# Slot lists by one-hot products, accumulating scatters into memory and a ring of two expert weight buffers, in a hybrid decoder layer

## The chip, the cores and the metric

The kernel runs on one core of one Trainium2 chip. The metric is the device time of one launch in microseconds (us), of which the median of a few runs is given. Five engines run side by side, each through its own instructions in order: TensorE (PE; its weight loads are shown as PEld), VectorE (DVE), ScalarE (ACT), GpSimd (POOL) and SyncE (SP). SP, ACT and POOL also issue transfers (DMA). Engines wait for each other through semaphores only.

## What is computed

The layer takes 1024 prompt tokens and 64 sample tokens (8 sequences of 8) of width 1024. The change touches its second half only, the output projection and the mixture of experts:

```python
h = x + jnp.einsum("btc,cd->btd", jnp.concatenate([o_da, o_hg], axis=-1), w_out)
y = h + _hier_moe(_rms(h, norm2_w), w_rg, b_rg, w_re, b_re, w_gate, w_up, w_down)
...
g_idx = jnp.argmax(g_logit, axis=-1)                      # one of 4 groups
top_v, top_i = lax.top_k(e_sel, TOP_K_INNER)              # 2 of its 4 experts
w_pair = jax.nn.softmax(top_v, axis=-1) * g_w
h = jax.nn.silu(jnp.einsum("btd,edf->btef", xn, w_gate)) * jnp.einsum("btd,edf->btef", xn, w_up)
h = h * gates[..., None].astype(h.dtype)
return jnp.einsum("btef,efd->btd", h, w_down)
```

There are 16 experts with 256 hidden columns each, so one expert has 3 MB of weights (gate, up and down, 1 MB each). All 1088 tokens choose 2 experts: 2176 pairs of token and expert. All of it is in float32.

## The kernel before

The program has phases, one behind the other, each a block that all engines enter and leave together: norm, input projection, attention, the recurrence (hgrn), decode, then `mix_phase` (line 1614) and `moe_phase` (line 1939). The first five stay as they are.

**mix_phase** works on 9 tiles of 128 tokens (the last has 64). SP loads the output weights in 8 pieces of 512 KB into a pair of buffers `wst` (line 1687), so piece k waits until piece k-2 is split. ACT rounds a piece (line 1807), DVE takes the rest of it (line 1841), and PE multiplies 48 times a tile (line 1760); of tile 0 the first half follows the pieces one by one. DVE adds x into a resident tile `Y` (line 1837). ACT norms it, SP stores the normed rows in memory (`hn_rows`, line 1673), PE turns them and multiplies by the router's weights (lines 1772, 1781). Behind the last tile DVE works out each token's two experts, its weights `w1` and `w2`, and its two places `pos1` and `pos2` (line 1922) in a list in which each expert's tokens fill whole slots of 128 rows: 32 slots at most. Then the list is turned round, from places by token to tokens by slot: POOL writes the token numbers to memory with 18 indirect scatters (line 1741), SP reads them back (line 1697), PE turns them (line 1793) and DVE casts them to `slot_tok` (line 1936).

**moe_phase** goes through 32 slots, two at a time in a loop; slots behind the last used one do tiny matmuls instead (lines 2071 and 2094). For slot i:

- POOL gathers 128 rows of `hn_rows` by `slot_tok` into one of two buffers (line 2013), as soon as slot i-2 is turned;
- PE turns them (`turn_x`, line 2037), DVE evacuates (line 2164), PE multiplies by gate and up (`up`, line 2066, 16 matmuls), ACT and DVE make the hidden rows, PE turns those and multiplies by the down weights (`down`, line 2087, 8 matmuls);
- ACT copies the left half of the result out of PSUM (line 2131), DVE the right half (line 2175), ACT stores both in `expert_rows` (line 2135).

SP holds three experts' weights in a ring. It loads expert e when the last slot of expert e-3 is done (lines 1980 to 1982), and only then tells PE that expert e-1 has landed (`landed`, line 1986). The order on PE is written out by hand; the loop's body is, with j from 1:

```python
with pe.Fori(1, SLOTS // 2 - 1) as j:
    turn_x(j * 2 + 1, 1, j)
    up(j * 2, 0)
    down(j * 2 - 1, 1)
    turn_x(j * 2 + 2, 0, j + 1)
    up(j * 2 + 1, 1)
    down(j * 2, 0)
```

So `turn_x(i+3)` stands right behind `down(i)`, and `up(i+2)` behind that.

Behind the last slot POOL gathers, for each of the 9 token tiles, the two result rows of each token (line 2027), DVE multiplies them by `w1` and `w2` and adds them to `Y` (lines 2205 and 2207), and ACT stores `Y` to the output (line 2153).

Of the kernel before, what the change touches and what calls it, by code (L numbers as in the profile page):

```python
# [20 lines left out]
F32 = mybir.dt.float32  # L21
# [7 lines left out]
D = 1024  # L29
KD = D // 128  # L30
SEQ = 1024
# [13 lines left out]
TOP = 2  # L45


SLOTS = (TOP * 1088 - NE) // 128 + NE
RING = 3
# [46 lines left out]
def build(nc, a, out):  # L96
    with ExitStack() as ctx:
# [19 lines left out]
        m.qbd = sb("qbd", [128, HEADS, DB, 32])  # L117
        m.kS = sb("kS", [128, HEADS, NS])
        m.hn_rows = nc.dram_tensor("hn_rows", (TOK, D), F32, kind="Internal").ap()
        m.slot_rows = nc.dram_tensor("slot_rows", (SLOTS * 128, 1), F32, kind="Internal").ap()  # L120
        m.expert_rows = nc.dram_tensor("expert_rows", (SLOTS * 128, D), F32, kind="Internal").ap()
# [5 lines left out]
        with ExitStack() as early:  # L127
            m.xh = early.enter_context(nc.sbuf_tensor("xh", [128, KD, TOK], F32R))
            m.xl = early.enter_context(nc.sbuf_tensor("xl", [128, KD, TOK], F32R))
            norm_phase(nc, a, m)  # L130
            proj_phase(nc, a, out, m)
            attention_phase(nc, a, out, m)
        hgrn_phase(nc, a, out, m)
        decode_phase(nc, a, out, m)
        with ExitStack() as late:
            m.Y = late.enter_context(nc.sbuf_tensor("Y", [128, TILES, D], F32))
            sb = lambda n, s, dt=F32: late.enter_context(nc.sbuf_tensor(n, s, dt))
            m.w1 = sb("w1", [128, TILES])
            m.w2 = sb("w2", [128, TILES])
            m.pos1 = sb("pos1", [128, TILES], I32)  # L140
            m.pos2 = sb("pos2", [128, TILES], I32)
            m.slot_tok = sb("slot_tok", [128, SLOTS], I32)
            m.tile_expert = sb("tile_expert", [1, SLOTS], I32)
            m.tile_ring = sb("tile_ring", [1, SLOTS], I32)
            m.cum = sb("cum", [1, NE], I32)
            mix_phase(nc, a, m)
            moe_phase(nc, a, out, m)
# [13 lines left out]
def load_ln_exp(nc, act):  # L161

    act.add_instruction(mybir.InstLoadActFuncSet(name=nc.get_next_instruction_name(), engine=mybir.EngineType.Activation,
                                                 act_func_set_id=LN_EXP_SET, ins=[], outs=[]))

# [1448 lines left out]
def mix_phase(nc, a, m):  # L1614
# [3 lines left out]
    with ExitStack() as ctx:  # L1618
        sb, sem = scope(nc, ctx)
        wst = sb("m_wst", [128, 2, D])  # L1620
# [17 lines left out]
        tokf = sb("m_tokf", [128, TILES])  # L1638
        zero = sb("m_zero", [SLOTS, 128])
# [7 lines left out]
        third = sb("m_third", [1, SLOTS], I32)  # L1647
        rows_t = sb("m_rows_t", [SLOTS, 128])
        wo_in = [sem("m_wo_in0"), sem("m_wo_in1")]
# [10 lines left out]
        zeroed, scattered, rows_in = (sem(f"m_{n}") for n in ("zeroed", "scattered", "rows_in"))  # L1660
        sel_ready, counted, pos_ready, rows_done = (sem(f"m_{n}") for n in ("sel_ready", "counted", "pos_ready", "rows_done"))
# [6 lines left out]
        @block.sync  # L1668
        def _(sp):
            def store(t):  # L1670

                sp.wait_ge(hs_ready, t + 1)
                sp.dma_start(m.hn_rows[t * 128:t * 128 + rows(t), :], hs[0:rows(t), t % 2, :]).then_inc(hn_stored[t % 2], 16)

            for t in range(TILES):
                if t >= 2:
                    store(t - 2)
                u, n = t % 2, rows(t)
                if t >= 2:
                    sp.wait_ge(h_ready, 2 * (t - 1))  # L1680
                src = xp[t, :, :] if t < NT else a.x_sample.rearrange("b t d -> (b t) d")
                sp.dma_start(xb[0:n, u, :], src).then_inc(x_in[u], 16)
                if t == 0:
                    for k in range(KD):
                        if k >= 2:
                            sp.wait_ge(w_split, k - 1)
                        sp.dma_start(wst[:, k % 2, :], wo_d[:, k, :]).then_inc(wo_in[k % 2], 16)
                    with nc.allow_non_contiguous_dma("small router weights"):
                        sp.dma_start(wr[:, :, 0:NG], wrg).then_inc(wr_in, 16)
                        sp.dma_start(wr[:, :, NG:NR], wre).then_inc(wr_in, 16)  # L1690
                        sp.dma_start(br[:, 0:NG], a.b_router_grp[0, :].partition_broadcast(128)).then_inc(wr_in, 16)
                        sp.dma_start(br[:, NG:NR], a.b_router_exp[0, :].partition_broadcast(128)).then_inc(wr_in, 16)

            store(TILES - 2)
            store(TILES - 1)
            sp.wait_ge(scattered, 16 * 2 * TILES)
            sp.dma_start(rows_t[:, :], m.slot_rows.rearrange("(i p) o -> i (p o)", p=128)).then_inc(rows_in, 16)
            sp.wait_ge(hn_stored[0], 16 * (TILES // 2 + 1))
            sp.wait_ge(hn_stored[1], 16 * (TILES // 2))

        @block.gpsimd
        def _(pool):
# [27 lines left out]
            do(pool.memset(zero[:, :], 0.0))  # L1730
            pool.dma_start(m.slot_rows.rearrange("(i p) o -> i (p o)", p=128), zero[:, :]).then_inc(zeroed, 16)
            do(pool.iota(tokf[:, :], [[128, TILES]], base=0, channel_multiplier=1, allow_small_or_imprecise_dtypes=True))
            do(pool.iota(tilef[:, :], [[1, SLOTS]], base=0, channel_multiplier=0, allow_small_or_imprecise_dtypes=True))
            for t in range(2, TILES):
                split_mix(t)
            pool.wait_ge(zeroed, 16)
            pool.wait_ge(pos_ready, 1)
            for p in (m.pos1, m.pos2):
                for t in range(TILES):
# [3 lines left out]
            pool.wait_ge(scattered, 16 * 2 * TILES)  # L1743

        POOL_ALL = EG + 10

        @block.tensor
        def _(pe):
# [42 lines left out]
            def turn_rows():  # L1791
                pe.wait_ge(rows_in, 16)
                pe.transpose(m.ps[:, 2, 0:SLOTS], rows_t[:, :], m.ident[0:SLOTS, 0:SLOTS]).then_inc(rows_done, 1)
# [6 lines left out]
            turn_rows()  # L1800

        @block.scalar
        def _(act):
            load_ln_exp(nc, act)
            for k in range(KD):
                act.wait_ge(wo_in[k % 2], (k // 2 + 1) * 16)
                act.activation(woh[:, k, :], wst[:, k % 2, :], ACT.Copy).then_inc(w_rounded, 1)
            step = Steps(act, act_step)
            for t in range(TILES):
# [5 lines left out]
                step(act.activation(hs[0:n, u, :], m.Y[0:n, t, :], ACT.Square, accum_out=ss[0:n, u:u + 1]))  # L1815
# [5 lines left out]
                act.activation(hs[0:n, u, :], m.Y[0:n, t, :], ACT.Copy, scale=ss[0:n, u:u + 1]).then_inc(hs_ready, 1)  # L1821
# [6 lines left out]
        def _(dve):  # L1828
            step = Steps(dve, dve_step)

            def add_x(t):
                u, n = t % 2, rows(t)
                dve.wait_ge(x_in[u], (t // 2 + 1) * 16)
                for b in range(2):
                    dve.wait_ge(mixed, 2 * t + b + 1)
                    c = slice(b * 512, b * 512 + 512)
                    dve.tensor_tensor(m.Y[0:n, t, c], m.ps[0:n, 2 * u + b, :], xb[0:n, u, c], ALU.add).then_inc(h_ready, 1)
# [398 lines left out]
```

## Time and profile before

| | us |
|---|---|
| median of 3 runs | 1708.18 |
| the runs | 1703.23 to 1713.62 |
| the profiled execution | 1701.33 |
| its span | 1699.6 |
| PE busy | 1186.3 (70%) |
| DVE busy | 587.8 (35%) |
| ACT busy | 421.6 (25%) |
| POOL busy | 238.3 (14%) |

The span goes from the first to the last instruction of the profiled execution; the sum of the prediction is made against it. All times of rows are counted in us from its start. In a row of the timeline stand its start, its duration, the engine with the line of the kernel, the operation and what it writes and reads, and, in square brackets, how long the engine had been idle before it and who ended that. A "q" behind an engine is the part that issues transfers. A busy PE isn't PE at its peak: the clock that it was granted is one of two levels, 0.5 and 1.0 of full speed (1.2 and 2.4 GHz).

### The profile page before, as it was taken

To read this page: it belongs to the slowest core of one execution; us is meant where nothing else is said; L and a number is where in the kernel's file an instruction comes from. 1 tells how busy PE (TensorE), PEld (TensorE's weight loads), DVE (VectorE), ACT (ScalarE), POOL (GpSimd) and SP (SyncE) were. 2 spreads that over 40 slices of the span, in tenths; PEclk is the share of its full clock that TensorE was granted. 3 is DMA by queue.
4 is the path that set the end of the run, shared out by engine and by line. 5 is a ranking of instruction groups with operands and counts; after the bars stand their busy time and mean duration, and the time that the engine had idled before them with its cause. 6 is when DMAs were issued, how large, how long until landed. Compare 5 with 4: busy or idle time off the path is not lost. (4 is left out here: it accounts for less than half of the span.)

```text
span 1699.6 us, 25103 instructions
## 1 busy us (share of the span) xinstructions
PE 1186.3 (70%) x9177; PEld 883.0 (52%) x9178; DVE 587.8 (35%) x953; ACT 421.6 (25%) x726; POOL 238.3 (14%) x249
## 2 busy tenths in 40 slices
PE   3799995979797826654254454799606898888960
PEld 3799994868686724443122232577503344434440
DVE  5111112635445375663444352211311111112135
ACT  6101102444444355552011122211100010100020
POOL 5000000000000054550000001212041000000014
PEclk9999996989898956677677687798857999999965
DMA  4322002111212132212888885322026666686248
GB/s 108 100 76 76 3 23 77 52 54 48 63 51 65 42 106 82 62 45 70 283 295 292 282 289 184 114 75 69 19 79 230 205 239 222 222 282 241 94 160 315
DMA packets 157074, 229.20 MB, mean 135 GB/s; under 512 B 16337, under 2 KB 99586, under 8 KB 156994
## 3 DMA queue, kind: packets, MB, share of 16 engines
q1 hardware_dynamic: 140338, 170.02, 31.5%
q0 software_dynamic: 10816, 36.86, 6.1%
q10 hardware_dynamic: 5840, 21.24, 3.1%
q8 instruction: 52, 0.85, 0.2%
q14 instruction: 28, 0.23, 0.0%
HBM read 184.54 MB, written 41.44 MB: 133 GB/s over the span
## 5 line engine op out<-in xcount | busy, mean ns | idle before, releaser
L2066 PE MATMUL ps<-e_ring,e_spare 128*128 x400 | 183.0, 612 | 27.4 <-SPq L1986 27.4
L1433 PE MATMUL ps<-d_KT,d_q 32*32 32x512 f32 x1024 | 51.0, 849 | 129.0 <-DVE d_KT L1556 129.0
L2066 PEld LDWEIGHTS ps<-e_ring,e_spare 128*128 128x128 f32 x400 | 76.4, 196 | 117.8 <-issue 117.8
L2087 PE MATMUL ps<-e_ring,e_hT 128*128 x200 | 92.4, 605 | 19.5 <-ACT e_hT L2127 19.5
L1556 DVE STREAM_TRANSPOSE d_KT<-d_K 128x2048 f32<-128x2048 f32 x32 | 73.8, 2306 | 80.1 <-DMA d_K<-in_cache_k 80.1
L616 PE MATMUL ps<-xh,a_wh 128*128 128x384 f32 (+1 forms) x288 | 101.3, 352 | 0.0
L1433 PEld LDWEIGHTS ps<-d_KT,d_q 32*32 32x32 f32 x1024 | 21.4, 125 | 153.4 <-DVE d_KT L1556 94.3
L616 PE MATMUL ps<-xl,a_wh 128*128 128x384 f32 (+1 forms) x288 | 97.1, 337 | 0.0
L616 PE MATMUL ps<-xh,a_wl 128*128 128x384 f32 (+1 forms) x288 | 96.9, 337 | 0.0
L2123 ACT ACTIVATE e_sg<-ps 128x256 f32<-128x256 f32 x32 | 12.3, 384 | 278.4 <-PE ps L2066 264.8
L436 PE MATMUL ps<-p_wvl,xh 128*128 128x256 f32 (+1 forms) x288 | 81.3, 282 | 0.0
L436 PE MATMUL ps<-p_wvh,xl 128*128 128x256 f32 (+1 forms) x288 | 81.3, 282 | 0.0
L436 PE MATMUL ps<-p_wvh,xh 128*128 128x256 f32 (+1 forms) x288 | 81.3, 282 | 0.0
L2169 DVE TENSOR_TENSOR e_hid<-e_sg,ps 128x256 f32<-128x256 f32 x32 | 13.4, 420 | 187.8 <-ACT e_sg L2123 187.8
L1760 PE MATMUL ps<-m_woh,m_mh 128*128 128x512 f32 (+1 forms) x144 | 63.1, 438 | 18.9 <-DVE m_wol L1841 18.9
L488 DVE COPY p_vs<-ps 128x256 f32<-128x256 f32 (+1 forms) x36 | 15.3, 424 | 173.2 <-PE ps L436 173.2
L937 POOL TENSOR_TENSOR h_X<-h_X,h_q 128x512 f32<-128x512 f32 (+1 forms) x28 | 58.7, 2120 | 81.4 <-ACT h_X L1106 41.6
L2087 PEld LDWEIGHTS ps<-e_ring,e_hT 128*128 128x128 f32 x200 | 35.9, 189 | 61.2 <-issue 61.2
L1517 ACT ACTIVATE d_PT<-ps 128x512 f32<-128x512 f32 x32 | 18.4, 596 | 178.4 <-PE ps L1451 178.4
L1760 PE MATMUL ps<-m_wol,m_mh 128*128 128x512 f32 (+1 forms) x144 | 61.4, 426 | 0.0
L1760 PE MATMUL ps<-m_woh,m_ml 128*128 128x512 f32 (+1 forms) x144 | 61.3, 425 | 0.0
L2175 DVE COPY e_spare<-ps 128x512 f32<-128x512 f32 x32 | 22.1, 691 | 107.7 <-PE ps L2087 97.4
(330 smaller groups left out, 2485.8 us busy)
## 6 DMA issues: line engine op xcount, KB each, us to landing
d_K<-in_cache_k SPq DMA_DIRECT2D x128, 256.0 KB, 3.7
d_V<-in_cache_v SPq DMA_DIRECT2D x128, 256.0 KB, 3.7
e_ring<-in_w_gate SPq DMA_DIRECT2D x16, 1024.0 KB, 6.4
e_ring<-in_w_up SPq DMA_DIRECT2D x16, 1024.0 KB, 11.3
e_ring<-in_w_down SPq DMA_DIRECT2D x16, 1024.0 KB, 13.2
expert_rows<-e_spare ACTq DMA_DIRECT2D x32, 512.0 KB, 2.6
zT<-a_zs POOLq DMA_DIRECT2D x12, 544.0 KB, 3.0
a_w<-in_w_in SPq DMA_DIRECT2D x12, 512.0 KB, 3.8
```

What stands on the lines that cost most here:

```text
L436: ins = pe.matmul(m.ps[0:rows(j), 6 + j % 2, 0:256], left[:, k, cols(j)], right[:, k, :], start=(k == 0 and i == 0), stop=(k == KD - 1 and ...
L488: dve.tensor_copy(vs[0:rows(j), j, :], m.ps[0:rows(j), 6 + j % 2, 0:256]).then_inc(v_read, 1)
L616: ins = pe.matmul(m.ps[:, 7, 0:w0], left[:, n % 2, k, :], right[:, k, c0:c0 + w0], start=(k == 0 and j == 0), stop=(k == KD - 1 and j == 2))
L937: pool.tensor_tensor(xo, xo, qo, ALU.mult).then_inc(x_ready, 1)
L1433: ins = pe.matmul(m.ps[32 * h:32 * h + 32, q, :], q4[32 * q:32 * q + 32, j, h, b, :], KT[32 * q:32 * q + 32, 4 * h + j, :, :].rearrange("p ...
L1517: act.activation(PT[:, n % 2, :], m.ps[:, 5 + n % 2, :], ACT.Copy).then_inc(pt_ready, 1)
L1556: dve.transpose(KT[:, :, g * PG:g * PG + PG, :], i).then_inc(kt_ready, 1)
L1760: ins = pe.matmul(m.ps[0:n, 2 * u + b, :], left[:, u, k, 0:n], right[:, k, b * 512:b * 512 + 512], start=(k == 0 and i == 0), stop=(k == K ...
L2066: ins = pe.matmul(m.ps[:, 2 + u, :], xgT[:, u, k, :], up_k[:, bass.ds(r * KD + k, 1), :].squeeze(1), start=(k == 0), stop=(k == KD - 1))
L2087: ins = pe.matmul(m.ps[:, 6 + b, :], hT[:, u, f * 128:f * 128 + 128], down_w[:, bass.ds(r * FC + f, 1), b * 512:b * 512 + 512].squeeze(1), ...
L2169: dve.tensor_tensor(hid[:, u, :], sg[:, u, :], m.ps[:, 2 + u, FF:2 * FF], ALU.mult).then_inc(hid_ready, 1)
L2175: dve.tensor_copy(oE[:, u, 512:1024], m.ps[:, 7, :]).then_inc(o_right, 1)
```

## The change

There are four edits, all in the last two phases.

1. The list by slot is made on the core. DVE compares each place's row (0 to 127) and slot (0 to 31) with counters, which gives one-hot matrices, and PE sums products of these over 9 tiles and 2 choices: token numbers and token weights by slot, 32 columns each. The 18 scatters, the read back and the turning fall away.
2. `Y` and `expert_rows` fall away. The first half's result h is written over x in `xb` and stored by SP in memory (`y_rows`). In the experts' loop ACT and DVE multiply by the token's weight while they evacuate, and POOL adds the 128 rows into `y_rows` with an accumulating indirect scatter, each of which waits until the one before has landed. At the end SP copies `y_rows` to the output, memory to memory, in 5 transfers. The loop over 9 tiles behind the slots falls away.
3. The ring of weights holds two experts, not three. Its buffers live through both phases: the output weights use part of it as four staging buffers instead of two, and experts 0 and 1 are loaded in the mix phase. In the loop SP loads expert e when expert e-2 is done, waits for it, and tells PE.
4. On POOL gathers and scatters share one order.

```diff
-RING = 3
+RING = 2
...
+def load_expert(sp, a, m, e, r):
...
+    sp.dma_start(up[:, :, 0:FF], wg_d[e, :, :, :]).then_inc(m.expert_in[r], 16)
+    sp.dma_start(up[:, :, FF:2 * FF], wu_d[e, :, :, :]).then_inc(m.expert_in[r], 16)
+    sp.dma_start(down, wd_d[e, :, :, :]).then_inc(m.expert_in[r], 16)
...
+            def store(t):
+
+                u, n = t % 2, rows(t)
+                sp.wait_ge(h_ready, 2 * t + 2)
+                sp.dma_start(m.y_rows[t * 128:t * 128 + n, :], xb[0:n, u, :]).then_inc(y_stored[u], 16)
                 if t == 0:
...
+                    sp.dma_start(m.y_rows[TOK:TOK + 128, :], xb[:, u, :]).then_inc(spare_stored, 16)
+                sp.wait_ge(hs_ready, t + 1)
+                sp.dma_start(m.hn_rows[t * 128:t * 128 + n, :], hs[0:n, u, :]).then_inc(hn_stored[u], 16)
+            for k in range(KD):
+                if k >= WS:
+                    sp.wait_ge(w_split, k - WS + 1)
+                sp.dma_start(wst[:, k % WS, :], wo_d[:, k, :]).then_inc(wo_in[k % WS], 16)
+                if k == 2:
+                    load_x(0)
+            load_x(1)
...
+            load_expert(sp, a, m, 0, 0)
+            sp.wait_ge(w_split, KD)
+            load_expert(sp, a, m, 1, 1)
+            for t in range(TILES):
+                store(t)
+                if t + 2 < TILES:
+                    sp.wait_ge(y_stored[t % 2], (t // 2 + 1) * 16)
...
+                    load_x(t + 2)
...
-            for p in (m.pos1, m.pos2):
-                for t in range(TILES):
-                    n = rows(t)
-                    pool.indirect_dma_start(m.slot_rows, bass.IndirectOffsetOnAxis(ap=p[0:n, t:t + 1], axis=0),
-                                            tokf[0:n, t:t + 1], None).then_inc(scattered, 16)
...
+                    for t in range(TILES):
+                        ins = pe.matmul(m.ps[:, 2, 0:2 * SLOTS], row_of[j][:, t, :],
+                                        slot_of[j][:, t, :, :].rearrange("p c s -> p (c s)"),
+                                        start=(j == 0 and t == 0), stop=(j == TOP - 1 and t == TILES - 1))
...
+            for j in range(TOP):
+                step(dve.tensor_tensor(row_of[j][:, :, :], within[:, :].unsqueeze(1).to_broadcast([128, TILES, 128]),
+                                       posr[:, j, :].unsqueeze(2).to_broadcast([128, TILES, 128]), ALU.is_equal))
+                do(dve.tensor_tensor(slot_of[j][:, :, 0, :], slot[:, :].unsqueeze(1).to_broadcast([128, TILES, SLOTS]),
+                                     poss[:, j, :].unsqueeze(2).to_broadcast([128, TILES, SLOTS]), ALU.is_equal))
+                for c in (1, 0):
+                    step(dve.tensor_tensor(slot_of[j][:, :, c, :], slot_of[j][:, :, 0, :],
+                                           value[:, j, :, c].unsqueeze(2).to_broadcast([128, TILES, SLOTS]), ALU.mult))
...
-                load(e, r)
-                landed((r - 1) % RING, turn if r else turn - 1)
...
+                load_expert(sp, a, m, e, r)
+                landed(r, turn)
...
+            for t in range(0, NT, 2):
+                sp.dma_start(out.y_prompt[0, t * 128:t * 128 + 256, :], m.y_rows[t * 128:t * 128 + 256, :]).then_inc(y_stored, 16)
...
+            def columns(i, u):
+                pool.tensor_copy(rows_w[:, u:u + 1], m.slot_w[:, bass.ds(i, 1)])
+                pool.tensor_copy(rows_to[:, u:u + 1], m.slot_to[:, bass.ds(i, 1)]).then_inc(to_ready, 1)
+
+            def scatter(i, u, turn):
+                pool.wait_ge(to_ready, i + 1)
+                pool.wait_ge(o_left, i + 1)
+                pool.wait_ge(o_right, i + 1)
+                if u:
+                    pool.wait_ge(o_added[0], turn * 16 + 16)
+                elif turn is not None:
+                    pool.wait_ge(o_added[1], turn * 16)
+                pool.sem_inc(pool_gate, 1)
+                pool.indirect_dma_start(m.y_rows, bass.IndirectOffsetOnAxis(ap=rows_to[:, u:u + 1], axis=0),
+                                        oE[:, u, :], None, compute_op=ALU.add).then_inc(o_added[u], 16)
             gather(0, 0, None)
             gather(1, 1, None)
-            with pool.Fori(1, SLOTS // 2) as j:
+            columns(0, 0)
+            columns(1, 1)
+            gather(2, 0, 1)
+            scatter(0, 0, None)
+            gather(3, 1, 1)
+            scatter(1, 1, 0)
+            with pool.Fori(1, SLOTS // 2 - 1) as j:
                 for u in range(2):
-                    gather(j * 2 + u, u, j)
+                    columns(j * 2 + u, u)
+                    gather(j * 2 + u + 2, u, j + 1)
+                    scatter(j * 2 + u, u, j)
...
+                act.wait_ge(to_ready, i + 1)
+                act.activation(oE[:, u, 0:512], m.ps[:, 6, :], ACT.Copy, scale=rows_w[:, u:u + 1]).then_inc(o_left, 1)
...
+                dve.wait_ge(to_ready, i + 1)
+                dve.tensor_scalar(oE[:, u, 512:1024], m.ps[:, 7, :], rows_w[:, u:u + 1], None, ALU.mult).then_inc(o_right, 1)
```

The order on PE in the experts' loop stays as it is.

## Rows read from the trace of the kernel before

**Rows 1.** The page, part 1: busy us (share of the span) and instructions by engine.

```profile
PE 1186.3 (70%) x9177; PEld 883.0 (52%) x9178; DVE 587.8 (35%) x953; ACT 421.6 (25%) x726; POOL 238.3 (14%) x249
```

**Rows 2.** Who waited for whom from 1150 us on: us in total, times, longest.

```profile
PE ps L2066 <- SPq L1986: 27.4, 8, 10.8
```

**Rows 3.** Timeline of PE in the output weights' stage: first matmul, last piece.

```profile
1062.18 0.76 PE L1760 MATMUL ps<-m_woh,m_mh 128*128 128x512 f32 x1 [9.87 <-DVE m_wol L1841]
...
1082.30 0.80 PE L1760 MATMUL ps<-m_woh,m_mh 128*128 128x512 f32 x1 [1.03 <-DVE m_wol L1841]
```

**Rows 4.** DVE's line 1841, its instructions: ns min/median/max.

```profile
L1841 DVE TENSOR_TENSOR m_wol<-m_wst,m_woh x8: 1212/1226/2019, 1060.0 to 1081.0; 128x1024 fp32r<-128x1024 f32 x8
```

**Rows 5.** Timeline of the list by slot, from the places to `slot_tok`.

```profile
1235.94 0.17 DVE L1922 CAST pos<-m_posf 128x9 int32<-128x9 f32 x1
...
1263.32 0.19 DVE L1936 CAST slot_tok<-ps 128x32 int32<-128x32 f32 x1 [24.40 <-PE ps L1793]
```

**Rows 6.** Timeline: a narrow matmul group on PE, a DVE operation of 144 columns.

```profile
1218.76 1.89 PE L1781 MATMUL ps<-m_wr,m_xT 128*64 128x20 f32 x16 [0.52 <-DVE m_xT L1852]
...
1234.37 0.31 DVE L1920 TENSOR_TENSOR m_sel<-m_sel,m_pos 128x144 f32<-128x144 f32 x1
```

**Rows 7.** Timeline of the start of the experts' loop.

```profile
1265.10 1.01 POOL L2013 DMA_INDIRECT e_spare<-hn_rows,e_idx  x1 [0.85 <-POOL e_idx L2010]
...
1273.15 1.97 PE L2037 MATMUL ps<-ident,e_spare 128*128 128x128 f32 x8 [9.94 <-DMA e_spare<-hn_rows,e_idx]
...
1285.64 3.46 SPq L1982 DMA_DIRECT2D e_ring<-in_w_down  x1
...
1289.33 15.47 PE L2066 MATMUL ps<-e_ring,e_spare 128*128 x32 [10.80 <-SPq L1986]
```

**Rows 8.** Timeline of PE: down of slots 0, 3, 4, 23, and up of slot 5.

```profile
1306.48 3.69 PE L2087 MATMUL ps<-e_ring,e_hT 128*128 x8 [0.59 <-ACT e_hT L2127]
...
1352.92 3.70 PE L2087 MATMUL ps<-e_ring,e_hT 128*128 x8 [0.76 <-ACT e_hT L2127]
...
1357.33 7.03 PE L2066 MATMUL ps<-e_ring,e_spare 128*128 x16
...
1365.34 3.70 PE L2087 MATMUL ps<-e_ring,e_hT 128*128 x8 [0.76 <-ACT e_hT L2127]
...
1615.77 3.69 PE L2087 MATMUL ps<-e_ring,e_hT 128*128 x8 [0.76 <-ACT e_hT L2127]
```

**Rows 9.** Timeline around the first reload: SP's first issue, DVE's right half, POOL's gather.

```profile
1322.64 0.69 DVE L2175 COPY e_spare<-ps 128x512 f32<-128x512 f32 x1 [3.85 <-PE ps L2087]
1322.77 0.38 SPq L1980 DMA_DIRECT2D e_ring<-in_w_gate  x1
...
1323.63 0.18 POOL L2010 COPY e_idx<-slot_tok 128x1 int32 x1 [10.42 <-PE ps L2037]
1324.61 0.97 POOL L2013 DMA_INDIRECT e_spare<-hn_rows,e_idx  x1 [0.79 <-POOL e_idx L2010]
```

**Rows 10.** DMA issues from 1321 to 1327 us, KB each, us from issue to landing.

```profile
e_ring<-in_w_down SPq DMA_DIRECT2D x1, 1024.0 KB, 13.4
expert_rows<-e_spare ACTq DMA_DIRECT2D x1, 512.0 KB, 7.5
e_spare<-hn_rows,e_idx POOLq DMA_INDIRECT x1, 7.8
```

**Rows 11.** DMA issues from 1435 to 1440 us, where no weights are under way.

```profile
expert_rows<-e_spare ACTq DMA_DIRECT2D x1, 512.0 KB, 2.6
e_spare<-hn_rows,e_idx POOLq DMA_INDIRECT x1, 4.4
```

**Rows 12.** Timeline of PE: down of two empty slots, one behind the other.

```profile
1642.01 0.92 PE L2094 MATMUL ps<-e_ring,e_hT 128*128 128x4 f32 x4 [0.81 <-ACT e_hT L2127]
...
1646.20 1.02 PE L2094 MATMUL ps<-e_ring,e_hT 128*128 128x4 f32 x4 [0.72 <-ACT e_hT L2127]
```

**Rows 13.** Busy us (instructions) from the loop's end on; granted clock, DMA share, GB/s.

```profile
1654.20:1699.60 45.40, 0.00 (x0) 0.00 (x0) 23.68 (x19) 0.14 (x1) 19.30 (x18) 0.50 0.82 306
```

More of the change, by code:

```diff
@@ L145, in build @@
             m.cum = sb("cum", [1, NE], I32)
+            m.expert_in = [late.enter_context(nc.semaphore(f"expert_in{r}")) for r in range(RING)]
             mix_phase(nc, a, m)
@@ L1688, in _ @@
[L1688 to L1694, printed above, removed]
@@ new lines, in _ @@
+            for k in range(KD):
[5 more added lines that the diff above has]
+            load_x(1)
+            with nc.allow_non_contiguous_dma("small router weights"):
+                sp.dma_start(wr[:, :, 0:NG], wrg).then_inc(wr_in, 16)
+                sp.dma_start(wr[:, :, NG:NR], wre).then_inc(wr_in, 16)
+                sp.dma_start(br[:, 0:NG], a.b_router_grp[0, :].partition_broadcast(128)).then_inc(wr_in, 16)
+                sp.dma_start(br[:, NG:NR], a.b_router_exp[0, :].partition_broadcast(128)).then_inc(wr_in, 16)
@@ L1991, in replace @@
                 sp.wait_ge(tile_done, tiles + 1)
-                load(e, r)
-                landed((r - 1) % RING, turn if r else turn - 1)
-            for r in range(RING):
-                load(r, r)
+                load_expert(sp, a, m, e, r)
+                landed(r, turn)
             landed(0, 0)
@@ L2000, in _ @@
                     replace(j * RING + r, r, j)
-            replace(NE - 1, 0, NE // RING)
-            landed(0, NE // RING)
+            for u in range(2):
+                sp.wait_ge(o_added[u], SLOTS // 2 * 16)
+            for t in range(0, NT, 2):
+                sp.dma_start(out.y_prompt[0, t * 128:t * 128 + 256, :], m.y_rows[t * 128:t * 128 + 256, :]).then_inc(y_stored, 16)
+            sp.dma_start(out.y_sample.rearrange("b t d -> (b t) d"), m.y_rows[SEQ:TOK, :]).then_inc(y_stored, 16)
+            sp.wait_ge(y_stored, 16 * (NT // 2 + 1))
         @block.gpsimd
@@ L2020, in _ @@
             for u in range(2):
-                pool.wait_ge(o_stored[u], SLOTS // 2 * 16)
-            for t in range(TILES):
-                n, s = rows(t), t % 4
-                if t >= 4:
-                    pool.wait_ge(added, t - 3)
-                for j, p in enumerate((m.pos1, m.pos2)):
-                    pool.indirect_dma_start(back[0:n, s, j, :], None, m.expert_rows,
-                                            bass.IndirectOffsetOnAxis(ap=p[0:n, t:t + 1], axis=0)).then_inc(back_in[s], 16)
+                columns(SLOTS - 2 + u, u)
@@ L2030, in _ @@
+                scatter(SLOTS - 2 + u, u, SLOTS // 2 - 1)
         @block.tensor
@@ L2148, in _ @@
             rest(SLOTS - 1, 1, SLOTS // 2 - 1)
-            for t in range(TILES):
-                act.wait_ge(added, t + 1)
-                dst = out.y_prompt[0, t * 128:t * 128 + 128, :] if t < NT else out.y_sample.rearrange("b t d -> (b t) d")
-                act.dma_start(dst, m.Y[0:rows(t), t, :]).then_inc(y_stored, 16)
-            act.wait_ge(y_stored, 16 * TILES)
         @block.vector
```

212 lines of the change are left out of this document (98 added, 114 removed).

## The prediction

> **What bounds the kernel now.** I read the page first: PE is the busiest engine, but at 70% it is idle for 513 us of the span [rows 1], so the question is what PE waits for in the two phases that change. The phases ahead of them stay. The timeline then splits the rest into five stretches, with a different wait ending last in each.
>
> Output weights: PE's first matmul starts at 1062.18 and the last piece arrives at 1082.30, each time after DVE's split of a piece [rows 3]. The split itself takes 1.23 us [rows 4], and eight of them would take 10 us, so what paces the 20 us is the load, which may run only two pieces ahead. Projection and routing of the 9 tiles: PE is nearly always busy; the change leaves its work alone. List by slot: places at 1236.11, list at 1263.51, that is 27.4 us [rows 5], in which POOL issues its 18 scatters and DVE waits 24.4 us for PE, and PE for the read back. Start of the loop: from the list to the first `up` at 1289.33 it is 25.8 us, and the last 10.8 are a wait for SP, which can't say "landed" before it has issued all three experts' loads [rows 7]. The loop: PE is the bound. `down(3)` ends at 1356.62 and `down(4)` at 1369.04, so a slot takes 12.42 us [rows 8]. PE waits for weights 8 times, 27.4 us in all, 10.8 of them the first wait [rows 2]; the seven others, 2.4 us each, follow the seven experts that have a single slot. No gather ever ends a wait there: a gather is issued as soon as its buffer is free, some two slots ahead. End: behind the last slot 45.4 us of gathers, additions and stores with no PE work [rows 13].
>
> **Output weights.** Pieces may run four ahead. Piece k then waits for the split of k-4, and with landings every 1.7 us (512 KB at the 306 GB/s of [rows 13]) and 2.7 us for ACT and DVE behind the last, the last piece is there at about 1072.7 instead of 1082.3: -9.6 us. SP then issues 6 MB of expert weights ahead of `store(0)`. By the same rate they take 20 us, to about 1092, and x of tile 2 lands at about 1095; it is wanted when the first half of tile 2 is multiplied, at about 1102 (behind the last piece PE still has 1.3 + 7.3 us of tile 0, 11 of tile 1, 4 of turning and routing and 5.5 of tile 2), so PE's matmuls of tiles 0 and 1 cover it. If that cover were gone, up to 7 us would come back once. The stores of `y_rows` are issued beside those of `hn_rows`, in time that SP has. Extra: 0.
>
> **List by slot.** Removed: the 27.4 us. Added on DVE: two products and three small operations on the integer places less a cast, 0.8 us. Then for each choice one comparison of 1152 columns (1.38 us, scaled from 1.23 for 1024 [rows 4]) and three operations of 288 (0.46 each, from 0.31 for 144 [rows 6]), 2.86 us, 5.7 for both. PE follows: 18 instructions for a choice. The nearest group, 16 instructions of 20 columns, took 1.89 us [rows 6], 0.12 each. PE has been idle by then, and 8 turnings took 1.97 us after a pause [rows 7], 0.25 each. I take 0.24, 4.3 us for the second choice (2.2 by the other row). Last, four small DVE operations, 1.1 us. Together 11.9 us: -15.5 us (-17.6 by the other row). DVE's work on `tile_expert` (2.5 us) hides behind PE.
>
> **Start of the loop.** Both experts are in place, so what is late next is the first gather. It was issued 1.6 us after the list and landed beside 9 MB of weights, 8.05 us later [rows 7]. Alone it takes 4.4 us [rows 11]. Then `turn_x` 2.0, DVE 1.4 and the second `turn_x` 2.0: the first `up` comes 11.4 us after the list instead of 25.8: -14.4 us. So far -39.5 us.
>
> **The loop.** This is the largest term, and it comes from the order of two queues. POOL runs in order, and `gather(i+3)` stands behind `scatter(i)`, which waits for both halves of slot i. PE runs in order too, and `turn_x(i+3)` stands right behind `down(i)`. So a gather that had some two slots of time is now issued only after `down(i)`, and PE has nothing it may do until it lands. Count from the end of `down(i)`. DVE's right half: 0.7 us [rows 9]. POOL sees it and issues the scatter: start at 1.5, end at 2.5 (an indirect issue holds POOL for 0.97 [rows 9]). Three small copies of 0.2 and 0.8 us up to the issue [rows 9]: the gather is issued at 3.9. Alone it lands 4.4 us later (4.3 is the middle of five such places) [rows 11], at 8.2. The scatter's rows are in the same queue ahead of it. No accumulating transfer is in the trace. The nearest rows are a plain store of the same size, 2.6 us, and the gather, 4.4 [rows 11]. Since the scatter starts 2.4 us ahead, it costs the gather nothing if it is as quick as these, and 5 us if it is twice as slow as a gather. I take 1.5, near the rows: the gather is there at 9.7 (8.2 to 13.2).
>
> The Trainium skill (Collectives: The Full Stack, Part 3) says that a reduction inside a DMA reads two sources and writes one, and moves at about half a copy's rate for that reason. No row here shows it. By it the scatter's data would take about as long again as a copy's, and I would put the gather at 10.7 instead of 9.7: 29 us more over the 29 waits of the loop and its end, 2041.
>
> Behind the gather PE turns (1.9 after such a pause, 1.97 [rows 7]), runs `up` (7.8: 6.9 and 0.9 for the clock, since two of them after the pause took 15.47 [rows 7]), pauses 1.0 for the hidden rows, and runs `down` (3.7 [rows 8]): 14.4 us. A slot takes 9.7 + 14.4 = 24.1 us instead of 12.42.
>
> Where a weight load runs at the same time, everything is slower: the store takes 7.5 and the gather 7.8 us [rows 10] (about 8.1 each at the other twelve reloads). The gather is then there at 3.9 + 8.1 = 12.0 at the least, and at 17.4 if the scatter's extra 5.4 us all stand ahead of it. I take 13.5, near the lower end, since scatter and gather together are two users of the queues beside the weights where there were three. That makes 27.9 us a slot. The ring of two adds its own wait. SP issues the load 0.2 us after `down(i)` and the last part lands 14.7 us after it [rows 9, 10]. Where the next expert has a single slot, `up(i+2)` wants it at once: at about 16 us instead of 15.4, so 28.4. I take 28.1 for all slots with a load, seven of either kind.
>
> From `down(0)` (end 1310.17) to `down(23)` (end 1619.46) it was 309.3 us [rows 8]. It becomes 14 x 28.1 + 9 x 24.1 = 610 us: +301 us. With all lower ends: 7 x 26.4 + 7 x 27.2 + 9 x 22.6 = 579, +269. With all upper ones: 14 x 31.8 + 9 x 27.6 = 694, +384. The old waits for weights are inside the 309.
>
> **The end.** From `down(23)` to the span's end it was 80.1 us. `down(24)` now comes 16.8 us later (6.1 before, the gather's wait and 1 us of clock). Five empty slots of 4.2 us [rows 12] have the wait of 9.7 too: 5 x 14.3 = 71.5. The last two wait for a chain of scatters, each landed before the next is issued: 21 us. Then SP copies 4.4 MB from memory to memory. The rate of the old end, 306 GB/s [rows 13], gives 14.5 us; I add 1 for the end. Sum 125: +45 us (+30 with quick scatters, +91 with slow ones and a copy at half the rate).
>
> **Sum.** 1699.6 - 39.5 + 301 + 45 = 2006 us of span. The profiled run was 1.7 us above its span, which makes 2008, and the median 6.9 above that run; I take 2012 us, between them. The ends give 1959 and 2136 of span.
>
> **The rivals.**
>
> *Only the ring of two bites.* If gathers came early after all, a load would still start only when expert e-2 is done. A single-slot expert's period would be 14.7 + 13.4 = 28.1 instead of 12.42, 7 x 15.7 = 110 us; the seven others lose 1.4 us each, 10; the old waits and their clock (22) fall away: +98. With -39.5 and an end that gains 13 it gives 1745 us of span, 1752. For it: gathers never bound PE before. Against it: the order of `scatter(i)` and `gather(i+3)` can't be passed on an engine that runs in order. 5%.
>
> *Faster.* The loop keeps its 12.42 us a slot, because loads and gathers stay covered, and the old waits (22 us) go too: 1699.6 - 39.5 - 22 - 13 = 1625, 1632. Its place is `turn_x(i+3)`: it holds if PE waits there less than (39.5 + 13) / 23 = 2.3 us a slot. The gather alone takes 4.4 [rows 11]. 4%.
>
> *A slow scatter.* The accumulate takes more than twice a gather, say 15 us under the weights. Each scatter then holds back the gather behind it by 9 us or more, +5 a slot on the forecast: 29 x 5 = 145, 2157. 7%.
>
> *The start gives nothing.* If the one-hot work or the 6 MB of early loads collide with something, the 39.5 us are lost and the loop is as forecast: 2051. Inside the range; with the forecast 84%.
>
> **How the numbers follow.** The forecast's bounds are 1965 and 2143 with what lies around the span. Since both unknown costs at one end at once are unlikely above, I give 1950 to 2120, which leaves out the two small rivals below and most of the slow scatter. A measurement of this kernel can tell some 0.5% from no change. Faster 0.04, same 0.01, slower 0.95.
>
> **What would show each step.** In the changed profile PE's `turn_x` should have a wait of 8 to 15 us in nearly every slot, ended by the gather's landing, and the gather should be issued about 3.9 us after the end of `down`. PE's wait for SP before `up` should show up only behind single-slot experts and be short. The list should take some 12 us on DVE and PE, the first `up` come some 11 us behind it, and the last 20 us be SP's copy alone. The prediction is wrong if gathers land before `down` ends, if the accumulating scatter lands in under 2 or over 15 us, or if a period without a load is below 20 us.

## The result, and the profile after

The changed kernel takes 2052.5 us (2049.5 to 2058.8) against 1710.1 us (1703.2 to 1713.6) of the kernel before, measured side by side: ratio 1.201 [1.196, 1.206], so 342 us more. The profiled execution took 2049.5 us, with a span of 2047.8 against 1699.6, a difference of 348.2 us. D(i) below is the end of `down` of slot i.

| stretch | before | after | difference | forecast |
|---|---|---|---|---|
| to the start of the first `up` | 1289.3 | 1251.9 | -37.4 | -39.5 |
| first `up` to D(0) | 20.8 | 20.9 | 0 | 0 |
| D(0) to D(23), 23 slots | 309.3 | 643.9 | +334.6 | +301 |
| D(23) to the end of the span | 80.1 | 131.2 | +51.1 | +45 |

The page, first part 1 (busy us, share of the span, instructions), then the start of part 4 (shares of the span in the chain that ended last), then the group of `turn_x` in part 5 (busy, mean ns, idle before it and its releaser):

```profile
PE 1252.6 (61%) x9212; PEld 920.2 (45%) x9213; DVE 574.2 (28%) x947; ACT 424.9 (21%) x726; POOL 258.4 (13%) x313
...
DMA e_xg<-hn_rows,e_rows_from 11%; PE ps L2118 10%; PE ps L2139 5%; PE ps L2089 3%; DVE e_oE L2219 1%; POOL e_rows_w L2051 1%; DMA y_rows<-e_oE,e_rows_to 1%; ACT e_hT L2179 0%; ACT e_sg L2175 0%; PE ps L2146 0%; PE ps L2130 0%; POOL y_rows L2063 0%; POOL e_rows_from L2044 0%; POOL e_rows_to L2052 0%; PE ps L2123 0%
...
L2089 PE MATMUL ps<-ident,e_xg 128*128 128x128 f32 x256 | 61.9, 422 | 364.1 <-DMA e_xg<-hn_rows,e_rows_from 362.6
```

PE's busy time rose by 66 us against [rows 1], of which the list's new matmuls are 8; nearly all of the rest is the same work at a lower granted clock (last section). Its idle time rose from 513 to 795 us. The chain now leads through the gather first of all. Who waited for whom from 1200 us on (us in total, times, longest):

```profile
POOL y_rows L2063 <- DVE e_oE L2219: 650.4, 30, 26.8
...
PE ps L2089 <- DMA e_xg<-hn_rows,e_rows_from: 362.6, 30, 15.2
```

Read them as a pair: POOL stands at the scatter until DVE has the slot's product, 30 times, and PE stands at `turn_x` until a gather lands, 30 times and 12.1 us on average. Each holds the other up. PE's waits in the loop's 23 slots fall into two kinds: 9.6 to 10.4 us in 9 slots without a load (10.0 on average), 14.4 to 15.2 us in 14 slots with one (14.8). The wait of `up` for weights [rows 2] is gone: PE's line 2118 never waits for SP.

One slot without a load, from `down` to `down`, timeline of all engines (the answer to [rows 9] and [rows 8]):

```profile
1383.85 3.69 PE L2139 MATMUL ps<-ring,e_hT 128*128 x8 [0.76 <-ACT e_hT L2179]
...
1387.76 0.75 DVE L2219 TENSOR_SCALAR e_oE<-ps,e_rows_w 128x512 f32<-128x512 f32 x1 [4.01 <-PE ps L2139]
1389.50 1.59 POOL L2063 DMA_INDIRECT y_rows<-e_oE,e_rows_to  x1 [26.60 <-DVE e_oE L2219]
...
1392.30 0.99 POOL L2047 DMA_INDIRECT e_xg<-hn_rows,e_rows_from  x1 [0.79 <-POOL e_rows_from L2044]
...
1397.91 1.97 PE L2089 MATMUL ps<-ident,e_xg 128*128 128x128 f32 x8 [10.36 <-DMA e_xg<-hn_rows,e_rows_from]
...
1399.80 8.12 PE L2118 MATMUL ps<-ring,e_xgT 128*128 x16
...
1408.90 3.69 PE L2139 MATMUL ps<-ring,e_hT 128*128 x8 [0.76 <-ACT e_hT L2179]
```

`down` ends at 1387.54, the scatter starts 1.96 us later, the gather 4.76 us later, and PE has its rows after 10.37 us; 14.7 us on, the next `down` ends, at 1412.59. The period is 25.05 us, twice the 12.42 of [rows 8]; the nine slots of this kind take 24.76 us on average. The DMA issues of 1389 to 1393 us (KB or count, us to landing), the answer to [rows 11]:

```profile
y_rows<-e_oE,e_rows_to POOLq DMA_INDIRECT x1, 6.3
e_xg<-hn_rows,e_rows_from POOLq DMA_INDIRECT x1, 5.5
```

A slot with a load, from D = 1326.97 to 1357.14, 30.2 us (the 14 of this kind take 30.07 on average):

```profile
1327.15 0.37 SPq L175 DMA_DIRECT2D ring<-in_w_gate  x1
...
1328.74 1.60 POOL L2063 DMA_INDIRECT y_rows<-e_oE,e_rows_to  x1 [26.31 <-DVE e_oE L2219]
...
1331.57 1.00 POOL L2047 DMA_INDIRECT e_xg<-hn_rows,e_rows_from  x1 [0.80 <-POOL e_rows_from L2044]
...
1341.64 1.96 PE L2089 MATMUL ps<-ident,e_xg 128*128 128x128 f32 x8 [14.68 <-DMA e_xg<-hn_rows,e_rows_from]
...
1343.52 8.95 PE L2118 MATMUL ps<-ring,e_xgT 128*128 x16
```

Here the gather takes 9.9 us, beside 3 MB of weights. The weights are all there 15.1 us after D, and PE can use them only at 16.6, when the turning is done: PE never waits for the ring of two in this kernel, because the late gather covers it, by 1.5 us here.

The list and the start of the loop, the answer to [rows 5] and [rows 7]:

```profile
1228.26 0.17 DVE L1954 CAST m_posi<-m_posf 128x18 int32<-128x18 f32 x1
...
1231.59 4.10 PE L1820 MATMUL ps<-m_xT 128*128 128x64 f32 x18 [8.56 <-DVEq L1967]
...
1235.48 4.05 PE L1820 MATMUL ps<-m_slot_of,m_row_of 128*128 128x64 f32 x18
...
1240.37 0.19 DVE L1980 COPY slot_w<-ps 128x32 f32<-128x32 f32 x1
...
1246.71 1.97 PE L2089 MATMUL ps<-ident,e_xg 128*128 128x128 f32 x8 [7.18 <-DMA e_xg<-hn_rows,e_rows_from]
...
1251.88 15.48 PE L2118 MATMUL ps<-ring,e_xgT 128*128 x32
```

From the places (1228.22) to the list (1240.56) it is 12.3 us, and from there to the first `up` 11.3. The end:

```profile
2025.45 1.55 POOL L2063 DMA_INDIRECT y_rows<-e_oE,e_rows_to  x1 [4.99 <-DMA y_rows<-e_oE,e_rows_to]
2031.40 2.71 SPq L2034 DMA_DIRECT2D out_y_prompt<-y_rows  x4
```

The last scatter is issued when the one before has landed, and the last 16.4 us are SP's copy alone.

### The profile page after: what moved, and what is told of

Its sections match the earlier page's. It is cut to its first block and busy times, and to the rows that moved or that the text cites. A ratio compares the mean times of both kernels' runs of the same rounds, so it can differ in the third digit from the quotient of the medians.

```text
span 2047.8 us, 25333 instructions
## 1 busy us (share of the span) xinstructions
PE 1252.6 (61%) x9212; PEld 920.2 (45%) x9213; DVE 574.2 (28%) x947; ACT 424.9 (21%) x726; POOL 258.4 (13%) x313
## 5 line engine op out<-in xcount | busy, mean ns | idle before, releaser
L2089 PE MATMUL ps<-ident,e_xg 128*128 128x128 f32 x256 | 61.9, 422 | 364.1 <-DMA e_xg<-hn_rows,e_rows_from 362.6
L2089 PEld LDWEIGHTS ps<-ident,e_xg 128*128 128x128 f32 x256 | 49.5, 220 | 386.1 <-issue 367.2
L2118 PE MATMUL ps<-ring,e_xgT 128*128 x400 | 211.2, 688 | 0.0
L2207 DVE TENSOR_TENSOR e_xgT<-ps,n2w 128x512 f32<-128x512 f32 x64 | 41.2, 686 | 396.6 <-PE ps L2089 396.5
L2175 ACT ACTIVATE e_sg<-ps 128x256 f32<-128x256 f32 x32 | 12.3, 384 | 656.3 <-PE ps L2118 581.9
L2118 PEld LDWEIGHTS ps<-ring,e_xgT 128*128 128x128 f32 x400 | 87.7, 227 | 111.3 <-issue 111.3
L2063 POOL DMA_INDIRECT y_rows<-e_oE,e_rows_to x32 | 50.8, 1589 | 660.7 <-DVE e_oE L2219 650.4
L2139 PE MATMUL ps<-ring,e_hT 128*128 x200 | 94.4, 616 | 18.8 <-ACT e_hT L2179 18.8
L2139 PEld LDWEIGHTS ps<-ring,e_hT 128*128 128x128 f32 x200 | 36.7, 194 | 62.0 <-issue 62.0
L501 DVE COPY p_vs<-ps 128x256 f32<-128x256 f32 (+1 forms) x36 | 15.3, 424 | 173.5 <-PE ps L449 173.5
## 6 DMA issues: line engine op xcount, KB each, us to landing
ring<-in_w_up SPq DMA_DIRECT2D x16, 1024.0 KB, 11.9
```

What stands on the lines that cost most here:

```text
L2063: pool.indirect_dma_start(m.y_rows, bass.IndirectOffsetOnAxis(ap=rows_to[:, u:u + 1], axis=0), oE[:, u, :], None, compute_op=ALU.add).then ...
L2089: ins = pe.transpose(m.ps[:, k // 4, k % 4 * 128:k % 4 * 128 + 128], xg[:, u, k * 128:k * 128 + 128], m.ident[:, :])
L2118: ins = pe.matmul(m.ps[:, 2 + u, :], xgT[:, u, k, :], up_k[:, bass.ds(r * KD + k, 1), :].squeeze(1), start=(k == 0), stop=(k == KD - 1))
L2139: ins = pe.matmul(m.ps[:, 6 + b, :], hT[:, u, f * 128:f * 128 + 128], down_w[:, bass.ds(r * FC + f, 1), b * 512:b * 512 + 512].squeeze(1), ...
L2207: ins = dve.tensor_tensor(xgT[:, u, 4 * b:4 * b + 4, :], p, wn, ALU.mult)
```

## The experiments

Theory 1: the order of `scatter(i)` ahead of `gather(i+3)` on POOL ties each gather to a `down` that has just ended, and PE waits. Theory 2: the ring of two is what costs. Theory 3: the accumulating scatters cost by themselves.

**e1_order: the gather for slot i+3 ahead of the scatter of slot i.** The rest is as changed.

```diff
             gather(2, 0, 1)
+            gather(3, 1, 1)
             scatter(0, 0, None)
-            gather(3, 1, 1)
+            gather(4, 0, 2)
             scatter(1, 1, 0)
-            with pool.Fori(1, SLOTS // 2 - 1) as j:
+            with pool.Fori(1, SLOTS // 2 - 2) as j:
                 for u in range(2):
                     columns(j * 2 + u, u)
-                    gather(j * 2 + u + 2, u, j + 1)
+                    gather(j * 2 + u + 3, 1 - u, j + 1 + u)
                     scatter(j * 2 + u, u, j)
...
```

> The changed kernel with one thing moved: on GpSimd the gather for slot i+3 stands ahead of the scatter of slot i, not behind it. Theory 1 (the gather is held back by the scatter's wait for slot i, and TensorE stands still for it): the 30 waits at turn_x, 362.6 us, go almost wholly. Behind them the ring of two shows up for the first time: seven single-slot experts of about 28 us a slot, the others about 13, so 406 us from down(0) to down(23) instead of 643.9; the empty slots then go at the pace of the scatters, about 7.5 us each. Sum about 1769 us. Theory 2 (the ring of two is what costs, the order of the queue is harmless): no gain, about 2050 us. Theory 3 (the accumulating scatter is slow in itself and holds the queue's data): the gather still lands late, over 1950 us.

Measured: 1800.9 us (1798.8 to 1804.5), ratio to the kernel before 1.055 [1.053, 1.058]. Moving the gathers one place forward on one engine takes away 252 us of the 342. PE's waits in it, from 1200 us on:

```profile
PE ps L2124 <- SPq L2018: 102.0, 7, 14.7
...
PE ps L2095 <- DMA e_xg<-hn_rows,e_rows_from: 36.1, 13, 7.1
```

The waits for gathers fell from 362.6 to 36.1 us, and a wait that had been covered appeared: `up` waits for weights behind each of the seven experts with a single slot, 14.6 us each. Their periods are 29.8 us on average, 17.4 above 12.42, where the prediction's first rival had put 15.7 on a slot.

```profile
1302.13 9.60 PE L2124 MATMUL ps<-ring,e_xgT 128*128 x16 [14.53 <-SPq L2018]
```

It came out 32 us above what I expected, for two reasons. `up` behind such a pause takes 9.6 us in the middle and not 7.8. And the gather of slot i+3 is ahead of `scatter(i)` now, but still behind `scatter(i-1)`: it is asked for 4.8 us behind D(i-1) (1346.66 here) and wanted right behind D(i), 7.7 us later. Beside a load it lands in 9 to 10 us, which is some 2 us late. In the kernel before, a gather was asked for 2.0 us behind a `down` and wanted two `down`s later.

```profile
1351.43 1.00 POOL L2047 DMA_INDIRECT e_xg<-hn_rows,e_rows_from  x1 [0.80 <-POOL e_rows_from L2044]
...
1361.40 1.68 PE L2095 MATMUL ps<-ident,e_xg 128*128 128x128 f32 x8 [2.32 <-DMA e_xg<-hn_rows,e_rows_from]
```

**e2_ring3: the ring of three, and the changed order kept.** Room for the third place comes from tiles that are dead by then.

```diff
-RING = 2
+RING = 3
...
             load_expert(sp, a, m, 1, 1)
+            load_expert(sp, a, m, 2, 2)
```

(The second load stands at the start of the experts' phase, and the place of an expert is its number modulo 3.)

> The changed kernel with three expert buffers instead of two (the third shares its memory with x, the normed rows and their transposes in the mix phase and is filled at the start of the experts' phase; SP loads, waits and tells TensorE as in the changed kernel). Theory 1: no wait for weights was on the path, so 2050 us within 1%, the gathers' waits unchanged at about 360 us. Theory 2: the stalls of the ring go, at least 100 us less, below 1950 us.

Measured: 2048.3 us (2044.9 to 2050.4), ratio 1.200 [1.197, 1.203], the same as the changed kernel. PE's wait for gathers stayed at 361.4 us:

```profile
PE ps L2096 <- DMA e_xg<-hn_rows,e_rows_from: 361.4, 30, 15.0
```

So theory 2 falls as the cause of the slowdown (the intervals of the ratios overlap). With e1 the reading is sharper: the ring's cost is real, but lies under the gather's.

**e3_both: both repairs.** The edits of e1 and e2 together.

> Both together: gather ahead of the scatter, ring of three. Theory 1: neither the gathers nor the weights are late; from down(0) to down(23) some 290 us, less than the 309 of the kernel before since its seven waits of 2.4 us go; about 1655 us in all, which is faster than the kernel before by 3%. If the accumulating scatters get in the way of gathers or loads by themselves, it is 1700 us or more.

Measured: 1680.2 us (1678.9 to 1683.3), ratio 0.985 [0.982, 0.987]: 1.5% less than the kernel before, a small gain but clear of the noise. D(0) to D(23) is 315.1 us, near the 309.3 of before. Between 1300 and 1592 us PE's waits for the two suspects are:

```profile
PE ps L2102 <- DMA e_xg<-hn_rows,e_rows_from: 14.3, 7, 2.6
...
PE ps L2131 <- SPq L2022: 1.1, 1, 1.1
```

The gathers' wait is the one of some slots with a load, 2.2 us, as in:

```profile
1357.05 1.69 PE L2102 MATMUL ps<-ident,e_xg 128*128 128x128 f32 x8 [2.21 <-DMA e_xg<-hn_rows,e_rows_from]
...
1358.96 8.02 PE L2131 MATMUL ps<-ring,e_xgT 128*128 x16 [0.23 <-issue]
```

Against e1 the ring of three is worth 121 us here and was worth 4 at most in e2: the two costs don't add, the longer one hides the other. It is 25 us above what I expected, all of it in the loop, where I had allowed neither for the 2.2 us nor for the slower `up` (8.0) behind them. Those seven late gathers, with 7.7 us of lead as in e1, make nearly all of the 29 us by which the loop still lies above 23 slots of 12.42.

**e4_plain: the scatter without the accumulate**, order and ring as changed.

```diff
-                                        oE[:, u, :], None, compute_op=ALU.add).then_inc(o_added[u], 16)
+                                        oE[:, u, :], None).then_inc(o_added[u], 16)
```

> The changed kernel with a plain indirect scatter instead of the accumulating one: rows are written, not added, so the token's second expert and h are lost from y; everything else stays. It prices the accumulate. Theory 1: the scatter's issue goes from 1.6 to about 1.0 us and its landing from 6.3 to 3 to 4.4, so each gather comes 1 to 2.5 us earlier: 30 to 75 us less, about 2000 us. Theory 3 (the accumulate is the main cost): below 1850 us.

Measured once: 1999.6 us, 50 less than the changed kernel's profiled run: 40.3 between D(0) and D(23), 13.2 in the end, and 3.6 given back ahead of D(0). The scatter's line, first in the changed kernel, then here (issue ns min/median/max; the last line of each is the time to landing):

```profile
L2063 POOL DMA_INDIRECT y_rows<-e_oE,e_rows_to x32: 1555/1589/1629, 1274.5 to 2025.4; - x32
...
DMA to landing us min/median/max: 5.9/6.3/10.6
```

```profile
L2063 POOL DMA_INDIRECT y_rows<-e_oE,e_rows_to x32: 972/978/997, 1278.1 to 1978.6; - x32
...
DMA to landing us min/median/max: 3.3/3.4/8.8
```

The accumulate costs 0.6 us of POOL's time and 2.9 us of landing, and 1.6 us of PE's wait a slot (314.3 against 362.6 us over 30). The other 314 us stay with a plain scatter. With the gathers that much earlier the ring of two just begins to show: `up` waits for weights three times, 1.7 us in all. Theory 3 holds for a seventh of the loss.

**e5_list: the one-hot list alone**, in the kernel before. Ring, scatters and the copies of Y as before.

> The kernel before with edit 1 alone (list of rows by slot from one-hot products); ring of three, plain scatters and both copies of Y stay. Theory 1 (the list's own steps, in the changed kernel 12.3 us from the second position to the finished list against 27.4 before): 15 us less, 1706 - 15 = 1691 us, ratio 0.991, and the list finished at about 1248 us of the span. Theory 2 (the start of the loop waits for something else that is late anyway, the weights of experts 0 and 1): within 0.3% of before, 1701 to 1711 us.

Measured: 1692.5 us (1687.8 to 1695.1) against 1711.7, ratio 0.989 [0.987, 0.991], 19 us less (15 to 22 by the interval). In its timeline the list is ready 11.6 us behind the second position's reduction:

```profile
1238.84 0.30 DVE L1917 TENSOR_REDUCE m_posf<-m_sel 128x9 f32<-128x144 f32 x1
...
1250.55 0.19 DVE L1942 TENSOR_SCALAR slot_tok<-ps 128x32 int32<-128x32 f32 x1 [2.99 <-PE ps L1787]
```

From the places to the list it is 11.4 us now against 27.4 in the kernel before, and the first `up` starts 13.2 us earlier (1276.13 instead of 1289.33), still behind a wait of 10.5 us for SP's weights:

```profile
1276.13 17.04 PE L2072 MATMUL ps<-e_ring,e_spare 128*128 x32 [10.46 <-SPq L1992]
```

So this part is a gain by itself, and theory 2 of this run falls. By the profiled runs the gain is 13 us and by the medians 19, so its size is known to some 5 us only.

**e6_chain: the order alone**, in the kernel before. One wait, nothing else; no scatter is added to POOL's queue and no place of the ring is lost.

```diff
                     pool.wait_ge(x_turned, i - 1)
+                    if not (isinstance(i, int) and i < 3):
+                        pool.wait_ge(o_left, i - 2)
+                        pool.wait_ge(o_right, i - 2)
```

> The kernel before with one wait more and nothing else: from slot 3 on the gather of slot i waits until both halves of the product of slot i-3 have left PSUM, which is the place that the changed order on POOL's queue gives it. No accumulate, a ring of three, the old list, and Y written by plain scatters. Theory 1 (the order of gather behind the product's end is what costs): with the gather asked for 2.0 us after down's end and landing 4.3 us (7.5 to 8.1 us beside a load) later, 20.9 us a slot without a load, 24.7 with one, 530 us from the first down to the 24th against 309 before, some 40 us more behind that, together about 1960 us (1900 to 2010), with PE waiting some 8 us for the gather at the turning of x in nearly every slot. Theory 2 (the order is harmless by itself, the accumulating scatters cost): 1700 to 1720 us.

Measured once: 1986.2 us, 274 more than the median of before beside it (1711.7). D(0) to D(23) is 543.4 us instead of 309.3, and from there to the end 126.5 instead of 80.1. A slot in its timeline, and PE's longest wait in the table of waits:

```profile
1531.01 0.96 POOL L2016 DMA_INDIRECT e_spare<-hn_rows,e_idx  x1 [0.79 <-POOL e_idx L2013]
...
1535.67 1.97 PE L2040 MATMUL ps<-ident,e_spare 128*128 128x128 f32 x8 [6.68 <-DMA e_spare<-hn_rows,e_idx]
...
1537.52 8.20 PE L2069 MATMUL ps<-e_ring,e_spare 128*128 x16
```

```profile
PE ps L2040 <- DMA e_spare<-hn_rows,e_idx: 246.2, 30, 10.5
```

`down` ends at 1529.00, the gather is asked for 2.0 us later and its rows are there at 6.7; D to D is 21.4 us (I had worked out 20.9, and 24.7 beside a load, where 25.4 came on average). This is the direct proof, if from a single run, whose difference is far above any spread seen here: the dependence alone, put into the kernel that had nothing else changed, gives four fifths of the loss.

**e7_late2: e3 with expert 2's load held back** until the gathers of slots 0 and 1 have landed.

```diff
+            sp.wait_ge(x_in[0], 16)
+            sp.wait_ge(x_in[1], 16)
             load_expert(sp, a, m, 2, 2)
```

> The version with both repairs (gather of slot i+3 ahead of the scatter of slot i, and a ring of three) with one more wait on SP: expert 2's load is issued only when the gathers of slots 0 and 1 have landed. Theory 1 (in that version the first gather took 10.35 us of PE's wait because expert 2's load shared the memory with it; alone it takes 5.5 to 7.2): the first up starts 3 to 5 us earlier, about 1676 us against 1680, ratio to before 0.982. Theory 2 (the load of expert 2 then lands too late or the gain is taken back by the next load): no change, 1680 us, with PE waiting for SP at expert 2's first up.

Measured: 1684.2 us (1677.8 to 1687.1), ratio 0.984 [0.982, 0.987]: the same as e3. The first gather did get quicker: PE's wait for it fell from 10.35 to 7.10 us, and the time from its issue to the first `up` from 12.8 to 10.1.

```profile
1250.25 1.97 PE L2104 MATMUL ps<-ident,e_xg 128*128 128x128 f32 x8 [7.10 <-DMA e_xg<-hn_rows,e_rows_from]
```

But D(0) to D(23) took 318.7 us against 315.1, and the place is the one that theory 2 named: at the first `up` of expert 2 PE waits 2.4 us for SP where it waited 1.1 in e3, its `up` takes 8.83 us instead of 7.13, and the slot 17.6 instead of 15.3. That covers 2.4 of the 3.6 us; the rest is spread over other slots, and one profile of each can't say whether it is more than chance.

## Why the prediction was right, step by step

**What bounds the loop: right, and shown from both sides.** The prediction's step was that a gather with two slots of time is asked for only behind `down(i)`, and that `turn_x(i+3)` stands right behind it. e1 takes the order out of the changed kernel and the waits go from 362.6 to 36.1 us. e6 puts it into the kernel before and they rise to 246.2.

The loop's +334.6 us can be laid out by these runs, one part on top of the other: the order alone 234 (e6), the accumulate 40 (e4 against after), and 60 for the rest, which is mainly a plain scatter on POOL's queue ahead of each gather. That last part is a difference of profiles and no run of its own, but the traces nearly account for it: in e4 the gather is asked for 4.14 us behind `down` where e6 has 2.02, which is 49 us over 23 slots, and beside a load it takes 8.6 us to landing on average where e6 has 8.1, 7 us over 14 slots. The ring of two adds 4 us at most (e2).

**The slot without a load: right, 0.7 us short.** 24.1 predicted, 24.76 found on average. The scatter starts at 1.96 and not 1.5, and its issue holds POOL 1.59 us and not 0.97, so the gather is asked for at 4.8 instead of 3.9. It lands in 4.7 to 5.5 us (5.2 on average), 0.9 above the middle of 4.3 that it has without a scatter ahead, where I had put 1.5. My estimate for the unseen scatter was too high by 0.6 in the landing and too low by 0.6 in the issue, which I had taken from the gather's: that the two nearly cancel is luck. The rest was 14.7 against 14.4.

**The slot with a load: 2 us short, and this is most of the miss.** 28.1 predicted, 30.07 found on average; 14 of them make 28 of the 34 us. The rows are there at 14.8 and not 13.5, of which 0.8 is the later issue. I had argued the 13.5 down with scatter and gather as two users of the queues beside the weights where there had been three. That was a misreading: [rows 10] shows two there as well, the store and the gather. `up` took 8.7 us on average and not 7.8. The row I had taken that from holds two `up`s, 15.47 us [rows 7]; I halved it, but the second of them ran without a pause (7.03 [rows 8]), which leaves 8.4 for the first. The half of the slots for which I let the ring of two decide, at 28.4, never had it: the gather was later.

How long `up` takes behind a pause isn't a simple matter of the pause. In the middle it is 8.2 us behind 10 us and a turning, 8.8 behind 15 and a turning and 9.6 right behind e1's 14.5, but single ones go from 7.7 to 9.3 behind either of the first two, and in the kernel before `up` took 8.82 and 7.13 us behind waits of 2.2 and 2.4.

**The rule of half a copy's rate.** The Trainium skill (Collectives: The Full Stack, Part 3) would have put the gather at 10.7 us behind `down`, and 10.0 was found on average (10.4 in the slot shown), against my 9.7. That it comes near is luck: 0.9 us of it are the later issue of the gather, which the rule has nothing on, and the scatter ahead delays the gather's landing by 0.9 us and not by the 2.5 that the rule would have meant. On the scatter itself the trace agrees with the rule in direction, and finds more: the last scatter of each kernel runs alone, and its packets move in 3.3 us where the plain one of e4 takes 1.4 for the same 0.5 MB.

**Ahead of the loop: right, 2.1 us short.** Output weights -8.4 instead of -9.6: their last piece of work starts at 1073.94 instead of 1082.30 [rows 3]. List: 12.3 us where I had 11.9, and the narrow matmuls took 0.23 us each as taken. e5 shows it as a gain of its own. Start of the loop: 11.3 us behind the list where I had 11.4. The 9 tiles in between took 0.5 us more. The early loads collided with nothing that PE waited for, as costed.

**The end: right in kind, 6 us short.** `down(24)` came 19.3 us behind `down(23)` and not 16.8, its matmuls alone taking 5.7 us behind 13.5 us in which PE had little to do, where I had 3.7 and one for the clock. The five empty slots took 14.75 each (14.3), the last scatters 21.7 (21) and the copy 16.4 (15.5).

**The span and the median.** The sum was 2006 for a span of 2047.8. The median lies 4.7 us above the span, where I had added 6.

**The rivals.** *Only the ring of two bites* didn't happen, but its condition was made in e1, and there its price was about right: 17.4 us at each single-slot expert (15.7), and e1 is 121 us above e3. *Faster* gave as its sign that `turn_x` waits under 2.3 us a slot. That sign was not enough: e1 has it, 15.5 us in seven waits of the loop, and still takes 1801 us, since `up` then waits for weights. With the ring of three as well, e3 has it too, 14.3 us in seven waits, and takes 1680 us. I had put a span of 1625 on it and e3's is 1678.0: 28 of the 53 us are the loop (315.1, where 309.3 less the old waits made 287), 19 the end (86 where I had 67, since the empty slots still wait for gathers and scatters), and 6 the way to D(0), with 10.35 us of wait for a first gather that shares the memory with expert 2's load. *A slow scatter* was wrong: 10.6 us at most beside weights, not 15. *The start gives nothing* was wrong: it gave 37.4.

## What to carry to other kernels

On an engine that issues in order, ask of each issue what the one ahead of it waits for: a prefetch behind a store of results starts only when those results are there. Count how long before its use it is then asked for (22.8 us in the kernel before, 7.7 in e1 and e3, and none in the changed kernel, where it is asked for 4.8 us after PE wants it) and set that against its landing beside the heaviest traffic. Put the next gather ahead of the scatter, and take a place out of a ring only after having looked at what then becomes the longest wait, because a wait that is covered today (102 us of weights here) appears whole when its cover goes. The chain has a second half that no run moved: PE stands at `turn_x(i+3)` while the rows of `up(i+2)`, next in its order, are already turned. What that order, or a third buffer for the gathered rows, would give is not known. The parts of a change are worth pricing one by one: here a list made without memory traffic was worth 1.1% alone and was buried under an order worth 16%.

## What the runs showed of the hardware beyond what I had expected

An accumulating indirect scatter of 128 rows of 4 KB holds POOL for 1.59 us at its issue where a plain one holds it 0.98, and lands in 6.3 us against 3.4 (medians of after and e4); beside 3 MB of weights it takes 10.6 at most, where the plain one takes 8.8. Where no weights are under way, a gather right behind the accumulating scatter lands in 4.7 to 5.5 us in the loop, behind the plain one in 4.0 to 4.6, and without a scatter (e6) in 4.2 to 4.5: a plain scatter 2.2 us ahead costs the gather's landing nothing. And the granted clock reaches into work that is the same: the changed kernel and e3 run the same 9212 instructions on PE, in 1252.6 us of busy time at a mean granted clock of 0.79 and, where PE hardly pauses, in 1190.2 us at 0.85. `up` alone goes from 7.03 us at a granted clock of 1.00 [rows 8] to 8.12 at 0.88 and 8.95 at 0.79.
